# The router's work in another order on three engines, ahead of a mixture of experts

### What does this kernel compute?

```python
def moe_swiglu(h, w_router, wg, wu, wd):
    b, s, d = h.shape
    t = h.reshape(b * s, d)
    logits = (t @ w_router).astype(jnp.float32)
    top_v, top_i = lax.top_k(logits, TOP_K)
    gates = jax.nn.softmax(top_v, axis=-1)
    combine = jnp.sum(jax.nn.one_hot(top_i, N_EXPERTS, dtype=jnp.float32) * gates[..., None], axis=1)
    out = jnp.zeros_like(t)
    for e in range(N_EXPERTS):
        out = out + combine[:, e:e + 1].astype(t.dtype) * swiglu(t, wg[e], wu[e], wd[e])
    return out.reshape(b, s, d)
...
        x = x + moe_swiglu(h, router_w[i], moe_w_gate[i], moe_w_up[i], moe_w_down[i])
```

### What was edited?

The program's work is the same but for two filler matmuls (`keep_busy`, whose result nobody reads). On PE three of the four groups of token transposes are issued ahead of `rp`, followed by one filler, and the fourth group and the other filler behind it; the gather no longer waits for all four `hm` copies at once but for two ahead of each half, and the load of the largest count into a register comes behind the gather. On ACT only two of unit 0's quarters are rounded ahead of the `hm` copies, the exponential comes behind all four copies, and the third and fourth quarters are put ahead of the two token copies. On DVE the shares' work comes behind the first expert's selection, low parts and token parts, as does the register load, and low parts of weights and tokens alternate.

```diff
@@ -1036,20 +1036,22 @@
...
 
-            def router_transposes(g):
-                for t in range(2):
-                    G.wait_free(pe, "hm", 2 * g + t)
-                    for k in range(4):
-                        mm = pe.transpose(bank[G.bank("hm", 2 * g + t)][:, k * P:(k + 1) * P],
-                                          xg[:, 4 * g + k, t * P:(t + 1) * P], ident)
-                    G.filled(mm, "hm", 2 * g + t)
+            def router_transposes(i):
+                g, t = divmod(i, 2)
+                G.wait_free(pe, "hm", i)
+                for k in range(4):
+                    mm = pe.transpose(bank[G.bank("hm", i)][:, k * P:(k + 1) * P],
+                                      xg[:, 4 * g + k, t * P:(t + 1) * P], ident)
+                G.filled(mm, "hm", i)
             G.wait_free(pe, "rl")
...
             G.filled(router_rows(KB - 1), "rl")
-            for g in range(2):
-                router_transposes(g)
+            for i in range(3):
+                router_transposes(i)
+            G.wait_drained(pe, "nrm6")
+            keep_busy("nrm6", 1)
 
@@ -1059,15 +1061,16 @@
...
             G.filled(pe.matmul(rp[:, 2 * NE:3 * NE], ones, selr[:, 1, :], start=False, stop=True), "rp")
+            router_transposes(3)
+            keep_busy("nrm6", 1)
             G.wait_drained(pe, "rp")
-            most = pe.value_load(cnt_i[0:1, 0:1])
-            for i in range(4):
-                G.wait_drained(pe, "hm", i)
-
-            def gather(it, m):
+
+            def gather(it, m, have=None):
 
...
                 for kb in range(KB):
+                    if have:
+                        have(kb)
                     for t in range(2):
@@ -1145,7 +1148,13 @@
...
 
-            gather(0, M1)
+            def have_tokens(kb):
+                if kb % 4 == 0:
+                    for i in (0, 1) if kb == 0 else (2, 3):
+                        G.wait_drained(pe, "hm", i)
+            assert not {G.bank("hm", 2), G.bank("hm", 3)} & {4, 5}
+            gather(0, M1, have_tokens)
+            most = pe.value_load(cnt_i[0:1, 0:1])
             with pe.Fori(0, NE - 1) as e:
@@ -1539,29 +1548,27 @@
...
 
-            def high(it, u, m, full, base, reuse=True):
+            def high(it, u, m, full, base, reuse=True, quarters=range(4)):
 
...
                 act.wait_ge(full[s], it * 96 + 32 * (base[s] + u // MSLOT + 1))
-                for q in range(4):
+                for q in quarters:
                     if reuse:
...
             W(act, "rc", 6)
-            high(0, 0, M1, w_full, before_moe, False)
+            high(0, 0, M1, w_full, before_moe, False, range(0, 2))
             for i in range(4):
-                if i == 3:
-                    W(act, "r2", 0, 1)
-                    act.activation(comb.rearrange("p t e -> p (t e)"), comb.rearrange("p t e -> p (t e)"), ACT.Exp)\
-                        .then_inc(sems["rt"], 1)
                 evac("hm", i, hm[:, i % 2, (i // 2) * 512:(i // 2 + 1) * 512], scale=rcol[:, 0, i % 2:i % 2 + 1], width=512)
-            G.wait_drained(act, "rp")
-            most = act.value_load(cnt_i[0:1, 0:1])
-
-            def gathered(it, m):
-                for b in range(2):
+            W(act, "r2", 0, 1)
+            act.activation(comb.rearrange("p t e -> p (t e)"), comb.rearrange("p t e -> p (t e)"), ACT.Exp)\
+                .then_inc(sems["rt"], 1)
+            high(0, 0, M1, w_full, before_moe, False, range(2, 3))
+
+            def gathered(it, m, halves=range(2)):
+                for b in halves:
                     act.wait_ge(m["gat"], it * 2 + b + 1)
@@ -1592,7 +1599,11 @@
...
 
-            gathered(0, M1)
+            gathered(0, M1, range(0, 1))
+            high(0, 0, M1, w_full, before_moe, False, range(3, 4))
+            gathered(0, M1, range(1, 2))
+            G.wait_drained(act, "rp")
+            most = act.value_load(cnt_i[0:1, 0:1])
             with act.Fori(0, NE - 1) as e:
@@ -2139,19 +2150,20 @@
...
             W(dve, "r1", 0)
-            W(dve, "rt", 0)
-            dlink(dve.tensor_tensor(comb2, comb2, sel2, ALU.mult))
-            dlink(dve.tensor_reduce(den, comb, AX.X, ALU.add))
-            dlink(dve.reciprocal(den, den))
-            for t in range(2):
-                dlink(dve.tensor_scalar(comb[:, t, :], comb[:, t, :], den[:, t:t + 1], None, ALU.mult))
+
+            def shares():
+
+                W(dve, "rt", 0)
+                dlink(dve.tensor_tensor(comb2, comb2, sel2, ALU.mult))
+                dlink(dve.tensor_reduce(den, comb, AX.X, ALU.add))
+                dlink(dve.reciprocal(den, den))
+                for t in range(2):
+                    dlink(dve.tensor_scalar(comb[:, t, :], comb[:, t, :], den[:, t:t + 1], None, ALU.mult))
             G.wait_full(dve, "rp")
...
             G.drained(dve.tensor_copy(cnt_i[:, :], cntf[:, 0:1]), "rp")
-            G.wait_drained(dve, "rp")
-            most = dve.value_load(cnt_i[0:1, 0:1])
 
@@ -2160,16 +2172,16 @@
...
 
-            def low_tokens(it, m):
-                for b in range(2):
+            def low_tokens(it, m, halves=range(2)):
+                for b in halves:
                     a = slice(4 * b * CAP, 4 * (b + 1) * CAP)
...
 
-            def expert_low(it, u, m):
-
-                for q in range(4):
+            def expert_low(it, u, m, quarters=range(4)):
+
+                for q in quarters:
                     dve.wait_ge(m["hi"], (it * NU + u) * 4 + q + 1)
@@ -2217,8 +2229,14 @@
...
             select(0, 0, None, M1)
-            expert_low(0, 0, M1)
-            low_tokens(0, M1)
+            expert_low(0, 0, M1, range(0, 2))
+            low_tokens(0, M1, range(0, 1))
+            expert_low(0, 0, M1, range(2, 3))
+            low_tokens(0, M1, range(1, 2))
+            expert_low(0, 0, M1, range(3, 4))
+            shares()
+            G.wait_drained(dve, "rp")
+            most = dve.value_load(cnt_i[0:1, 0:1])
             dve.tensor_scalar(selT, const[0:CAP, 0:S], 0.0, None, ALU.mult).then_inc(M1["tev"], 1)
```

### What does the profiler show before the change?

One profiled execution on the slowest core, in us unless ns is written; L12 is line 12 of the kernel. 1 busy time (PEld: TensorE's weight loads), 2 busy tenths in 40 slices (PEclk: granted clock), 3 DMA queues, 4 the chain that ended last, 5 costly groups with the idle time before them and its releaser, 6 DMA issues.

```text
span 2407.3 us, 39686 instructions
## 1 busy us (share of the span) xinstructions
PE 2355.6 (98%) x14994; PEld 2023.5 (84%) x14994; DVE 1944.8 (81%) x2671; ACT 1519.8 (63%) x2074; POOL 0.8 (0%) x6
## 2 busy tenths in 40 slices
PE   8999999999999999999999999998999999999998
PEld 7999999999877777777777777776999999999998
DVE  6756877986588998989898989897796877887664
ACT  5655443545477878878787878786645553645552
POOL 0000000000000000000000000000000000000000
PEclk9999999999999999999999999999999999999999
DMA  9443778545579998989898999997323668323440
GB/s 370 166 155 141 291 299 340 216 192 228 210 272 357 343 366 334 366 335 364 336 363 336 365 342 358 354 352 299 140 106 131 223 241 332 141 106 141 178 156 18
DMA packets 88271, 623.69 MB, mean 259 GB/s; under 512 B 9764, under 2 KB 11464, under 8 KB 13384
## 3 DMA queue, kind: packets, MB, share of 16 engines
q1 hardware_dynamic: 87600, 621.28, 67.8%
q10 hardware_dynamic: 536, 0.53, 0.1%
HBM read 620.72 MB, written 1.05 MB: 258 GB/s over the span
## 4 chain that ended last, share of the span: by engine, by line
PE 90%; DVE 5%; ACT 2%; issue 1%; DMA 0%; SPq 0%; ACTq 0%; DVEq 0%
PE bank L653 14%; PE bank L655 14%; PE bank L654 14%; PE bank L673 10%; PE bank L677 10%; PE bank L674 10%; PE bank L874 3%; PE bank L873 3%; PE bank L871 3%; DVE ring_r L1707 2%; PE bank L1072 1%; PE bank L1218 1%; PE bank L1083 1%; DVE ring L1692 1%; PE bank L982 1%
## 5 line engine op out<-in xcount | busy, mean ns | idle before, releaser
L1707 DVE TENSOR_TENSOR ring_r<-ring,ring_r 128x1024 fp32r<-128x1024 f32 x402 | 489.5, 1222 | 183.2 <-ACT ring_r L1295 182.7
L1295 ACT ACTIVATE ring_r<-ring 128x1024 fp32r<-128x1024 f32 x402 | 423.1, 1056 | 306.9 <-PE bank L677 134.3
L673 PE MATMUL bank<-XH,ring_r 128*128 128x256 f32 x2000 | 493.0, 284 | 1.8 <-DVE ring_r L1707 1.8
L674 PE MATMUL bank<-XH,ring_r 128*128 128x256 f32 x2000 | 490.6, 283 | 0.0
L2174 DVE TENSOR_TENSOR ring_r<-ring,Z_r 128x1024 fp32r<-128x1024 f32 x336 | 409.1, 1224 | 44.8 <-ACT Z_r L1549 44.7
L2174 DVE TENSOR_TENSOR ring_r<-ring,mhat_r 128x1024 fp32r<-128x1024 f32 x336 | 406.5, 1220 | 35.3 <-ACT mhat_r L1549 34.0
L1549 ACT ACTIVATE Z_r<-ring 128x1024 fp32r<-128x1024 f32 x336 | 355.0, 1060 | 100.1 <-PE bank L655 100.0
L1549 ACT ACTIVATE mhat_r<-ring 128x1024 fp32r<-128x1024 f32 x336 | 355.2, 1061 | 89.4 <-PE bank L655 86.3
L673 PEld LDWEIGHTS bank<-XH,ring_r 128*128 128x128 f32 x2000 | 383.7, 192 | 3.1 <-DVE ring_r L1707 2.6
L674 PEld LDWEIGHTS bank<-XH,ring_r 128*128 128x128 f32 x2000 | 383.8, 192 | 0.1
L654 PE MATMUL bank<-ring_r,xn_r 128*96 128x512 f32 x896 | 351.6, 392 | 0.0
(11 more groups left out here) (351 smaller groups left out, 3638.3 us busy)
## 6 DMA issues: line engine op xcount, KB each, us to landing
ring<-in_experts SPq DMA_DIRECT2D x336, 1024.0 KB, 6.8
ring<-in_stream SPq DMA_DIRECT2D x245, 1024.0 KB, 7.3
ring<-in_stream SPq DMA_DIRECT2D x8, 512.0 KB, 6.1
xT<-in_xT SPq DMA_DIRECT2D x2, 512.0 KB, 4.6
mhat<-in_memT SPq DMA_DIRECT2D x1, 1024.0 KB, 16.7
swap<-in_early SPq DMA_DIRECT2D x1, 1024.0 KB, 19.2
swap<-in_late SPq DMA_DIRECT2D x1, 1024.0 KB, 10.2
out_T<-xn SPq DMA_DIRECT2D x8, 128.0 KB, 2.0
```

Of the source, the lines that this page charges most:

```text
L673: pe.matmul(dst, hi[:, a], x_hi(kb), start=(n == 0), stop=False)
L674: pe.matmul(dst, lo[:, a], x_hi(kb), start=False, stop=False)
L1295: act.activation(wh(Q), raw(Q), ACT.Copy).then_inc(sems["whi"], 1)
L1707: dve.tensor_tensor(raw(Q, ring_r), raw(Q), wh(Q).bitcast(F32), ALU.subtract).then_inc(sems["wlo"], 1)
```

### How long did it take before?

| | before |
|---|---|
| time, median of 3 runs | 2409.51 us (2409.15 to 2409.55) |
| profiled execution, time / span | 2409.11 us / 2407.3 us |
| PE busy | 2355.6 us (98%) |
| DVE busy | 1944.8 us (81%) |
| ACT busy | 1519.8 us (63%) |
| chain that ended last | PE 90%, DVE 5%, ACT 2%, issue 1% |
| one high part of a quarter, ACT L1549 | 1060 or 1061 ns |
| one low part of a quarter, DVE L2174 | 1220 or 1224 ns |

### Faster or slower?

The kernel needs nearly the same time, 0.31% less.

The changed kernel takes 2401.91 us (median of 7 runs, 2401.36 to 2403.65) beside 2409.34 us before: 7.43 us less, a ratio of 0.9969 (95% interval 0.9959 to 0.9978).

A forecast was written before the change was run, and what follows sets the result against it. TensorE was taken to set the time from the first expert product on. That product would start 7 us sooner (clock held) or 5.4 (dropped), less about 0.4 of waiting: likeliest gain 5.8, so 2403.7 us, range 2402.2 to 2405.8.

The forecast's parts named there:

- The exponential in VectorE's chain: Before the first gather: without the exponential in the chain, counts read at about 654.2 us, gather starts near 655.6, 4.5 sooner.
- The clock in the gather: First gather: if the clock holds, about half of 6.93 us and product 7 us sooner; if it drops, 5.4 us sooner.
- The end of the stage: Before the first expert product, clock held: ScalarE's work ends at 660.1, VectorE's last token part takes 0.56, product near 661.2 us.
- The loss behind it: Between VectorE's low parts of units 0 and 1: about 3.3 us of shares, register load and zero fills, TensorE waits about 0.4.
- The fillers: The filler matmuls on TensorE around the counts were called hidden; no size given.
- Slower by a low clock in the first unit: First unit at half clock: product takes 5.6 us more, VectorE's backlog a further microsecond, time 2411 us; slower given 0.03.
- The gain stays: Loop after the first expert product: limited by TensorE, so the gain should stay, 5 to 6.6 us, likeliest 5.8.

### Why the direction was right and the size too small

**The main cause.** The change let the first gather start 4.69 us sooner (6.33 instead of 11.02 us after a mark, the start of the router's last logit matmuls), and after TensorE's short idle time its clock was still 2.4 GHz in it, so that it took 3.78 us instead of 6.93, which is 3.15 us. Of the 4.69 us, 3.90 are VectorE's earlier reading of the counts, which no longer waits for the exponential (5.17 instead of 9.07 us after the mark), and 0.79 the way from there to the gather (1.16 instead of 1.95 us), where VectorE had idled 0.66 us for a register load. With 0.09 us lost behind the gather that is 7.75 us at the first expert product (11.46 instead of 19.21 us after the mark, the stage below); the span fell by 7.7 us, the time by 7.43.

**The exponential in VectorE's chain: right.** The forecast said that the counts would be read at about 654.2 us and the gather start near 655.6; they were read at 654.29, and it started at 655.45. The 1.2 us that it gave the selection hold only because the register load was moved behind it. In the changed kernel with only VectorE's shares put ahead of the counts again (2406.86 us) the gather started 10.20 us after the mark instead of 6.33, and 5.41 of the 7.75 us were gone. With only the shares moved in the old kernel (2408.24 us) the stage gained 3.04 us: the gather then waited for ScalarE's last token copy, which stood behind the exponential. The parts are thus not additive: the shares' move alone made the stage 3.04 us shorter (19.21 to 16.17 us), all the rest of the change without it 2.34 (to 16.87), and together they gave 7.75. That the copy must stand ahead of the exponential is read from what released the gather there; no run moved the copies alone, or TensorE's order alone.

**The clock in the gather: the step that failed.** The forecast had 7 us for a clock that holds and 5.4 us for one that drops, and took the middle of the two, less a loss of 0.4, for 5.8 us (2403.7) with a low edge of 2402.2 us. For the 5.4 it showed no working: it makes the drop cost 1.6 us, where half clock through nearly the whole gather had cost 3.15. The clock held. With TensorE idle for only 0.34 us the granted clock was 1.00 in every stretch from 655 to 669 us, where before, after 5.95 us of idle, it was 0.50 until past 666 us. The forecast had itself called the idle time little, and still gave a drop the same weight; that was worth about 0.8 of the 1.8 us between its 2403.7 and the measured 2401.91 us, and the two sizes below (0.6 and 0.4) the rest. In the seven traces the gather stayed at 1.00 behind idle times of 0.34 to 0.78 us and ran in part or mostly at 0.50 behind 3.58 to 5.95. That the clock made the old gather slow was shown with twelve filler matmuls, whose results nobody reads, in the old wait (2408.23 us): the same order, start after 11.02 us as before, 3.78 us instead of 6.93. The Trainium skill, in "TensorE: Matmul & The Clock Gate", section "Part 1: The HAM clock gate (the "warmup" mystery)", says that "the default state is throttled, and activity releases the throttle"; the trace agrees, with 1.00 in the gather behind the fillers and 0.50 behind the idle wait.

**The end of the stage: 0.6 us mis-sized.** For a held clock the forecast put the first product at 661.2 us; it came at 660.58. ScalarE's second token half ended at 659.76 (659.27 + 0.49) instead of 660.1, and the product followed VectorE's last part (to 660.44) by 0.14 us, where about half a microsecond had been allowed.

**The loss behind it: 0.4 us that didn't come.** About 0.4 us of waiting was forecast for the second unit, as the shares, the register load and the zero fills stand ahead of VectorE's first low part of it. They took 3.2 us (661.49 to 664.72), close to the 3.3 forecast, but that low part, some 1.2 us long, still ended near 665.9, ahead of the product at 666.22, which follows the one before it (665.99) by the usual 0.23 us.

**The fillers: not quite hidden, and not needed.** The forecast called the two filler matmuls hidden. Without them (2402.71 us) the clock stayed at 1.00 and the gather at 3.78 us, and the first product came 0.27 us sooner after the mark.

**Slower by a low clock in the first unit: didn't come.** The forecast's way to a slower kernel was half clock through the first unit's product; the granted clock was 1.00 there, from 660 to 667 us.

**The gain stays: right.** The forecast let the gain stand, as TensorE limits what follows. It was 7.7 us at the first product, at the last expert product of the same line (1668.1 to 1660.4 us) and in the span. The loop between the two products took 999.8 us both times.

### What carries over to other kernels?

Where the busiest engine waits at a stage boundary, follow the chain that frees it and take out what only shares a queue with it: here a softmax that decides nothing about which tokens are gathered, and a register load. Then count the work behind the wait at both clock levels, since a wait that disappears can also return the half speed of what followed, here 3.15 of 7.75 us. Undo each moved part by itself: one moved part may only uncover the next wait.

### What did the runs show that was not expected?

The clock's drop is not a fixed answer to a wait. In the changed kernel with VectorE's shares put ahead of the counts again, TensorE was idle for 4.22 us, and the clock was still 1.00 when the gather began at 658.96 us; it was 0.55 in the next microsecond and 0.50 after that, with the engine busy. With only the shares moved in the old kernel it had dropped to 0.50 by 658 us, within a wait of 3.58 us. The shorter wait thus had the slower gather: 6.26 us beside 5.41. Nor does a busy engine mean full speed: from 650 to 652 us, in the router, the granted clock was 0.50 in the kernel before and in the changed one, while TensorE's records fill that time.

Two kernels lost outside the stage most of what they gained in it: the old one with only the shares moved (stage 3.04 us shorter), and the old one with twelve fillers in the wait, which made the stage 2.72 us shorter. From the last expert product of line 653 to the last product of the gated layers (L871) their profiled executions took 727.9 us (1666.4 to 2394.3) and 728.3 us (1665.8 to 2394.1), against 726.0 in the kernel before, 726.4 in the changed one and 724.7 in the changed one with the shares ahead. That code is the same in all; one execution of each doesn't tell why, and the medians of such kernels, 0.9 us below the kernel before, can neither show nor deny their stage's gain.
